# A down projection's additions and sample rows moved in their queues, and a keys' product placed between two groups of transposes

**Profile.** How to read it: one execution, slowest core, us unless ns; L and a number is a source line. 1 busy time by engine, 2 the same in 40 slices (tenths; PEclk the granted TensorE clock), 3 DMA queues, 4 the chain that set the end, 5 groups by cost and what they waited for, 6 DMA issues and landing times.

```text
span 2816.7 us, 58528 instructions
## 1 busy us (share of the span) xinstructions
PE 2676.5 (95%) x23168; PEld 2430.7 (86%) x23168; DVE 1820.8 (65%) x2996; ACT 1340.7 (48%) x2520; POOL 141.9 (5%) x248
## 2 busy tenths in 40 slices
PE   6999998999999999899998999998989999999998
PEld 6998898999999778799997666666989999998787
DVE  4333328888888788633114777775259888887785
ACT  5363216555544434524215777775065545544342
POOL 0000000000000120000011000000000000000210
PEclk9999999999999999999999999999999999999999
DMA  4122212222222885322456777767122222226873
GB/s 150 58 68 69 77 53 72 84 68 76 83 68 94 284 267 186 126 76 85 131 168 225 247 243 242 248 226 252 47 79 69 83 68 76 83 69 227 277 243 119
DMA packets 244835, 385.06 MB, mean 137 GB/s; under 512 B 16200, under 2 KB 144734, under 8 KB 244652
## 3 DMA queue, kind: packets, MB, share of 16 engines
q1 hardware_dynamic: 209776, 283.10, 31.5%
q0 software_dynamic: 25536, 90.69, 9.2%
q10 hardware_dynamic: 9340, 8.66, 1.0%
HBM read 309.74 MB, written 72.64 MB: 136 GB/s over the span
## 4 chain that ended last, share of the span: by engine, by line
PE 82%; DVE 6%; ACT 5%; issue 4%; DMA 3%; SPq 0%; POOL 0%; ACTq 0%; DVEq 0%; POOLq 0%
PE ps L415 21%; PE ps L416 21%; PE ps L417 20%; PE ps L1313 2%; PE ps L1393 2%; PE ps L1385 2%; PE ps L1325 2%; PE ps L1411 2%; PE ps L1357 2%; PE ps L424 1%; PE ps L541 1%; PE ps L425 1%; DMA d_raw<-in_w_down_dram 1%; ACT k_t L1467 1%; DVE t_lo L1986 1%
## 5 line engine op out<-in xcount | busy, mean ns | idle before, releaser
L415 PE MATMUL ps<-w_hi,act_hi 128*128 128x256 f32 x1600 | 461.5, 288 | 6.4 <-ACT stage L768 1.7
L417 PE MATMUL ps<-w_hi,act_lo 128*128 128x256 f32 x1600 | 454.7, 284 | 0.0
L416 PE MATMUL ps<-w_lo,act_hi 128*128 128x256 f32 x1600 | 454.5, 284 | 0.0
L415 PE MATMUL ps<-t_hi,wa_hi 128*128 128x272 f32 x1408 | 405.9, 288 | 2.1 <-DVE up_u L2118 1.3
L416 PE MATMUL ps<-t_lo,wa_hi 128*128 128x272 f32 x1408 | 405.6, 288 | 0.0
L417 PE MATMUL ps<-t_hi,wa_lo 128*128 128x272 f32 x1408 | 404.3, 287 | 0.0
L415 PEld LDWEIGHTS ps<-w_hi,act_hi 128*128 128x128 f32 x1600 | 306.2, 191 | 16.9 <-issue 10.1
L415 PE MATMUL ps<-b_hi,wa_hi 128*128 128x272 f32 x1056 | 306.8, 291 | 11.5 <-ACT b_sum L1964 7.5
L416 PEld LDWEIGHTS ps<-w_lo,act_hi 128*128 128x128 f32 x1600 | 307.1, 192 | 0.0
L417 PEld LDWEIGHTS ps<-w_hi,act_lo 128*128 128x128 f32 x1600 | 306.7, 192 | 0.0
L416 PE MATMUL ps<-b_lo,wa_hi 128*128 128x272 f32 x1056 | 306.3, 290 | 0.0
(11 more groups left out here) (363 smaller groups left out, 5382.0 us busy)
## 6 DMA issues: line engine op xcount, KB each, us to landing
pk_raw<-in_cache_sb_k_dram SPq DMA_DIRECT2D x128, 384.0 KB, 3.6
w_raw<-in_w_up_dram SPq DMA_DIRECT2D x88, 512.0 KB, 4.9
d_raw<-in_w_down_dram SPq DMA_DIRECT2D x154, 256.0 KB, 3.6
gated<-g_out POOLq DMA_DIRECT2D x44, 544.0 KB, 3.0
gt<-gated SPq DMA_DIRECT2D x44, 288.0 KB, 4.4
pv_hi<-in_cache_sb_v_dram SPq DMA_DIRECT2D x32, 384.0 KB, 4.2
pv_lo<-in_cache_sb_v_dram SPq DMA_DIRECT2D x32, 384.0 KB, 4.1
pv_raw<-in_cache_sb_v_dram SPq DMA_DIRECT2D x32, 384.0 KB, 4.9
```

The lines of the kernel that those rows point to most:

```text
L415: pe.matmul(out, ahi, bhi, start=first, stop=False, **kw)
L416: pe.matmul(out, ahi, blo, start=False, stop=False, **kw)
L417: return pe.matmul(out, alo, bhi, start=False, stop=last, **kw)
```

**Timings so far.**

| what | before |
|---|---|
| median of 3 runs | 2814.93 us (2812.3 to 2821.67) |
| profiled execution, its own time | 2818.38 us |
| its span in the trace | 2816.7 us |
| PE busy | 2676.5 us, 95% of the span |
| DVE busy | 1820.8 us, 65% |
| ACT busy | 1340.7 us, 48% |
| chain that ended last, on PE | 82% |
| DMA over the span | 137 GB/s |

**Task.**

```python
for i in range(DEPTH):                                   # DEPTH = 2
    hp = rms_norm(xp, norm_mix[i])                       # 1024 prompt rows
    hs = rms_norm(xs, norm_mix[i])                       # 64 sample rows
    mkp, mvp = mem_kv(mem_prompt, norm_mem[i], w_mem_kv[i], mem_k_norm[i])   # 256 memory rows: keys and values
    ...                                                  # mixer, cross-attention, x = x + [...] @ w_out[i]
    up = rms_norm(x, norm_ffn[i]) @ w_up[i]              # 2 x 2816 columns
    conv = cb + sum(cw[j] * ext[:, j:j + T] for j in range(3))
    x = x + (silu(conv[..., :2816]) * conv[..., 2816:]) @ w_down[i]          # the down phase: 2816 -> 1024
```

**Modification.** It has three parts. DVE's additions of a slot stand ahead of the splits of the fourth step (k = 3) of the following slot, where they stood ahead of the fifth's (k = 4). In a slot's first step PE does the sample rows' two products behind the four row blocks, where they stood ahead. At the change of layer, the split of the first `w_mem_kv` unit and the turning of x group 0 come ahead of the norms of groups 1 and 2 on ACT and DVE, and PE multiplies the memory by that unit (`pe_kv(pe, l, 0)`) between the turning of group 0 and of groups 1 and 2. `sq_n` is another place for the squares that nobody reads.

```diff
@@ -268,6 +268,7 @@
         t2, t4, b22 = (Pair(n, phase0 + i * TB_SIZE, HK * HT) for i, n in enumerate(("t2", "t4", "b22")))
         TB = [b11, t1, t2, b21, t3, t4, b22]
         b21_sum = sb_at("b21_sum", [P, HK, HT], b22.at)
+        sq_n = sb_at("sq_n", [P, D], phase0 + 3 * TB_SIZE - size([P, 2, P]) - size([P, D]))
         diag2 = sb_at("diag2", [P, 2, P], act_hi_at + 4 * TB_SIZE)
         r = Region(phase0 + 3 * TB_SIZE)
         past_t = r("past_t", [P, NB, 2, 2 * NFT])
@@ -2311,13 +2312,17 @@
             U = NFT * (l + 1)
             E = ND * l
             pe.wait_ge(st_lo, NSTEP * l + s + 1)
-            if DN_X[n] is not None:
+
+            def sample_rows():
                 if k == 0:
                     if n == 0:
                         pe.wait_ge(part_ok, NPART * (U - 1) + PART_C21)
                     else:
                         pe.wait_ge(dn_ev, E + (0, 2, 0, 0, 0, 19, 23)[n])
-                last = mm2(pe, ps[:, DN_X[n], :], gs[e][:, :], dh[e][:, :], dl[e][:, :], k == 0, k == KH - 1)
+                return mm2(pe, ps[:, DN_X[n], :], gs[e][:, :], dh[e][:, :], dl[e][:, :], k == 0, k == KH - 1)
+
+            if DN_X[n] is not None and k:
+                last = sample_rows()
                 if k == KH - 1:
                     last.then_inc(dn_mm, 1)
             for b in range(4):
@@ -2348,8 +2353,10 @@
                            DN_NEW[n] and k == 0, k == KH - 1, skip_group_check=True)
                 if k == KH - 1:
                     last.then_inc(dn_mm, 1)
-                elif b == 3:
+                elif b == 3 and (k or DN_X[n] is None):
                     last.then_inc(st_pe, 1)
+            if DN_X[n] is not None and k == 0:
+                sample_rows().then_inc(st_pe, 1)
 
         DN_C = [[(4, 0)], [(4, 0)], [(0, 512), (0, 0)], [(0, 0)], [(0, 0)], [(0, 512)], [(4, 512)]]
 
@@ -2561,9 +2568,10 @@
                 act_norm(act, c, xt, GROUPS[0], lambda e, t: x_ready(e, t, 1, False), dump=sq_junk)
                 step_done(act, l, NSTEP - 1)
                 act_turn(act, c, mem_hi, [0, 1], KT, 40, False)
+                split_hi(act, kv0[1], kv0[1] % 2)
+                act_turn(act, c, act_hi, GROUPS[0], KT, 8, False)
                 for group in GROUPS[1:]:
-                    act_norm(act, c, xt, group, lambda e, t: x_ready(e, t, 1, False), dump=sq_junk)
-                split_hi(act, kv0[1], kv0[1] % 2)
+                    act_norm(act, c, xt, group, lambda e, t: x_ready(e, t, 1, False), dump=sq_n)
 
         def dve_ffn(dve, c, l):
             V = NFT * l
@@ -2650,7 +2658,7 @@
             dve_step(dve, l, 4)
             dve_gate(dve, U, False)
             for s in range(5, NSTEP):
-                if s % KH == 4:
+                if s % KH == 3 and s > KH:
                     dve_drain(dve, l, s // KH - 1)
                 dve_step(dve, l, s)
             if l == 0:
@@ -2659,6 +2667,8 @@
             dve_drain(dve, l, 6)
             if l == 0:
                 dve_turn(dve, c, mem_hi, mem_lo, [0, 1], KT, 40, False)
+                split_lo(dve, kv0[1], kv0[1] % 2)
+                dve_turn(dve, c, act_hi, act_lo, GROUPS[0], KT, 8, False)
 
         TAILS = [("p", 0, 2 * 2 * NFT)] + [("s", r0, nr) for r0, nr in ROWCH]
 
@@ -2811,7 +2821,8 @@
                     for group in GROUPS[1:]:
                         act_turn(act, c, act_hi, group, KT, 0, False)
                 else:
-                    act_turn_x(act, c, 8 * l)
+                    for group in GROUPS[1:]:
+                        act_turn(act, c, act_hi, group, KT, 8 * l, False)
                 act_kv(act, c, l)
                 act_in(act, c, l)
                 if l == 0:
@@ -2846,8 +2857,7 @@
                 else:
                     for group in GROUPS[1:]:
                         dve_diags(dve, c, group)
-                    split_lo(dve, kv0[l], kv0[l] % 2)
-                    for group in GROUPS:
+                    for group in GROUPS[1:]:
                         dve_turn(dve, c, act_hi, act_lo, group, KT, 8 * l, False)
                 dve_kv(dve, c, l)
                 dve_in(dve, c, l)
@@ -2871,9 +2881,12 @@
 
                     pe.wait_ge(dn_ev, ND - 4)
                     pe_mem(pe, c, l)
-                    pe_norm_x(pe, c)
-                    pe.wait_ge(turn_lo, c.turn)
+                    mem_turned = c.turn
+                    pe_norm_x(pe, c, GROUPS[:1])
+                    pe.wait_ge(turn_lo, mem_turned)
+                    pe.wait_ge(dn_ev, ND)
                     pe_kv(pe, l, 0)
+                    pe_norm_x(pe, c, GROUPS[1:])
                 else:
                     pe_norm_x(pe, c, GROUPS[:1])
                     pe_taps(pe)
```

**Forecast.** PE, busy 95%, was taken as the bound, with 24 us of waits at slot passages. Gains of 32.4 less 10.7 given back and 1.8 for clock, plus 2.0 at the change of layer, make 21.9: 2814.93 to 2793 us, range 2776 to 2806.

**Outcome.** New time over old: 0.994, so faster.

The changed kernel takes **2800.28 us** (median of 7, 2795.05 to 2806.01) where the one before takes 2814.93 (7 runs beside it): a ratio of **0.994, 95% interval 0.9927 to 0.9953**, or 13 to 21 us less. Predicted were 2793 us and 21.9 us less, with a range of 2776 to 2806; the forecast's own range, 2786 to 2796, is missed. The profiled execution takes 2799.39 (span 2797.7).

What follows compares the result with a forecast made beforehand.

Steps and rivals of the forecast that it cites:

- The waits removed: Down phases, passages from slot 0 to 1 and 1 to 2, both layers: gains of 6.6, 8.1, 8.1 and 4.9 us.
- the passage into slot 1: Slot 0 to 1: PE waits only some .6 us for the sample rows' bank; gains 6.6 us, in layer 1 8.1.
- slot 1 to 2: DVE's additions stood behind a sum idle 3.78 us for step 26's load; freed from it, gains 8.1 and 4.9 us.
- What is given back: Slots 2 and 3: PE catches up with the loads and waits 4.0 us before step 36; 5.7 and 5.0 us lost.
- I take 2.71, PE's own pitch, from 28 on: DVE's pace per step from step 28, in us, taken in place of 2.76 read from steps 38 to 45.
- The slower rival: Slots 2 to 4 run at the loads' round trip; break-even 3.23 us a step, slower by over 0.3% above 3.36; chance 0.04.
- 1.8 for one of two layers: Loss in us to a lower PE clock after the new wait before step 36; bounds 0 and 3.6.
- DVE's chain does not move: Rival: PE only takes up its lead at step 45; gain 4.9 + 4.0 + 4.7 + 2.0 = 15.6 us, 2799.3; chance 0.22.
- Slots 4 to 6: Passages from slot 4 to 5 and 5 to 6: additions done in time, 4.7 us gained.
- The change of layer: The weights' chain, begun by ACT's second split, starts the next layer 2.0 us earlier; bounds -1.5 and +6.5.
- the right signs named: Waits for x under 2 us, clock 1.00, new dl wait before step 36, next layer's product 2 us nearer group 1's turns.
- the signs of a wrong forecast: PE waits for dl in slot 1, step 36 comes without a wait, or the second keys' unit sets the next layer's start.

Runs made afterwards that it cites:

- e7: The kernel before, with POOL's stores of steps 22 to 27 issued in turn with its loads 16 to 21 of gt: 2811.82 us, ratio 0.9987.
- e5: The changed kernel, with the four loads of x[0..3] issued at SP's step 25 in place of steps 24, 26, 28, 30: 2803.48 us, ratio 0.9950.
- e12: e10 with eight buffers for the second block (d_two) in slots 2 and 3 in place of four: 2777.90 us, ratio 0.9847 to the kernel before.
- e3: The changed kernel, with POOL's stores of steps 22 to 27 issued in turn with its loads 16 to 21 of gt: 2786.05 us, ratio 0.9881.
- e10: The changed kernel, with POOL's stores early, slot 2's additions spread over steps 39 to 42, second unit split ahead of the turns: 2776.44 us, ratio 0.9855.
- e6: The changed kernel, with the second memory unit's splits on ACT and DVE ahead of the turns of groups 1 and 2: 2794.34 us, ratio 0.9916.

**Why the prediction was right, and where its sizes were off.**

**The waits removed.** It had 6.6 + 8.1 + 8.1 + 4.9 = 27.7 us up to step 23. Measured are 13.4 in layer 0 and 11.3 in layer 1, 24.7 (before, another .4 us of layer 1's lower clock lay behind step 23, and counts there). The mechanism is as told: the additions come early and the clock stays at 1.00 in both first passages. Short by 1.8 is the passage into slot 1 (5.7 and 7.2 for 6.6 and 8.1): PE stands 1.2 us in each layer before block 2, for slot 0's sample rows, and not the .6. For slot 1 to 2 the cause told was one of two: e7 shows that the ring of operand buffers would have held the additions without the load, for 3 us in each layer. The move of a step cures both, so the size held (7.7 and 4.1 for 8.1 and 4.9).

**What is given back** is the step that failed in size: 12.5 us forecast with the clock, 16.0 measured (8.7 in layer 0, 7.3 in layer 1 between steps 23 and 45). The place is right: layer 0's splits of step 28 end 89.8 us behind step 0, for 89.2 forecast (1006.1 less 916.91), PE catches up with the loads, and slot 2's eight additions stop it before step 36, by 3.1 and 3.7 us beyond PE's pitch for the 4.0 forecast. Two sizes were off. First, "I take 2.71, PE's own pitch, from 28 on": the splits of 28 to 35 came every 3.03 and 2.95 us, and PE lost 3.9 us in layer 0 by shorter waits ahead of step 36, for 1.7 forecast (1.3 in layer 1). The 2.76 from which that was taken stands in slots 3 and 4. There the changed kernel has 2.75 and 2.82, though its lead is less, so the pace was read rightly and does not hold in slot 2, where e5 and e12 give a part of the excess to the loads of x and to the round trip of four buffers. The slower rival, that this round trip becomes the pace, thus came in part, below its break-even of 3.23. Second, the clock: 1.8 for one of two layers was taken, and both stops were followed by 1.2 GHz: step 36 took 4.26 and 5.28 us for 2.72, a loss of 4.1.

That the loads of steps 26 on would stay where they were, since they hang on POOL's stores, was right and the heart of it: DVE's wait for step 26's block ended at 995.48 before and at 992.82 after, with a start of the phase 2.3 us earlier. e3 shows that it was POOL's order, and that the time given back was there to be had. No limit of the transfers forced the give-back: e10 comes to 28.9 of the 32.4 us.

**The number belongs to a rival.** "DVE's chain does not move" (chance 0.22) gives 15.6 us and 2799.3, the traces give 15.6 and the runs 2800.28. DVE's splits of step 45 in both layers, and PE's start on it in layer 1 (layer 0's, 1058.43, stands above), tell the two apart:

```profile
1054.33 0.68 DVE L2303 TENSOR_TENSOR dl<-d_two,dh 128x512 fp32r<-128x512 f32 x1
...
2688.92 0.69 DVE L2303 TENSOR_TENSOR dl<-d_two,dh 128x512 fp32r<-128x512 f32 x1
```

```profile
2693.51 0.39 PE L416 MATMUL ps<-dh,gh 128*128 128x512 f32 x1
```

Counted from step 0, these splits end 3.2 and 3.8 us earlier than before: up to step 25 the chain had moved by .3 and .7 only, and then the additions no longer stood in it at that place. PE's gain at step 45, 4.7 and 3.9 us, is this and 1.5 and .1 of its lead; by the rival all of it, 4.9 and 4.0, is lead. So the chain did move, and that the rival's number came is a coincidence: the mechanism was the forecast's, with more given back.

The Trainium skill (DMA: Bandwidth & Descriptors, Anatomy of one DMA — SWDGE (gpsimd) path) fits one transfer that GpSimd issues by 2.0 us and its bytes over 436 GB/s, 2.6 us for 256 KB. By it, with SP's loads taken as the same, an estimate, a load, the sum and a store would come to some 6 us, 1.5 a step with four buffers, and the round trip could not be the pace. Here many are under way together, and this trace disagrees: median times from issue to landing from 985 to 1002 in the changed kernel are

```profile
wd_s<-d_two POOLq DMA_DIRECT2D x7, 256.0 KB, 5.1
...
d_two<-in_w_down_dram SPq DMA_DIRECT2D x5, 256.0 KB, 4.7
```

With a sum of .7 and the issues that makes 11 us, 2.8 a step; step 30's load follows step 26's by 11.78, 2.95 a step. The Trainium skill's other figure, weighed in the prediction, 358 GB/s to HBM (DMA: Bandwidth & Descriptors, Specifications), is passed at the passages into slot 1: 391 and 386 GB/s over 3.3 us.

**Slots 4 to 6:** 4.7 forecast, 2.74 and 2.72 from step 45 to 76 measured, 5.5.

**The change of layer:** 2.0 forecast, 1.5 measured. ACT's second split starts 34.18 us behind step 76 (1186.47 less 1152.29) in place of 35.77, 1.6 earlier for the 2.0. That the chain of weights decides, not the 8.16 us wait, is shown by e6 from the other side. The wait for the second unit, 4.8 us long, costs nothing, as forecast: PE is through with that unit 2.1 us ahead of the start, and waits for the weights.

**The sum:** 24.7 - 16.0 + 5.5 + 1.5 = 15.6 (15.7 by these rounded terms) for 27.7 - 12.5 + 4.7 + 2.0 = 21.9. Of the right signs named, two came short: the waits for x fell to 2.4, not under 2, and the next layer's first product is as far from group 1's first high part as before (23.4 us, 23.3 before); it is that high part that comes 1.6 us earlier behind step 76. The others came, and the signs of a wrong forecast did not.

**What to carry to other kernels.**

When a wait is removed early in a pipeline, ask what the engine runs into with its new lead: here half of the gain was lost to a store that waited in another engine's queue behind loads that nobody needed yet, and to a block of additions that the old delay had covered. A pace read in two slots need not hold in the next, where other transfers run beside it; count the round trip of a buffer (load, use, store, next load, over the number of buffers). Two edits need not add up: the sample rows' place gave nothing alone and 2.8 and 4.8 us by step 23 beside the additions, POOL's order 3.8 us before the change and 9.6 behind it.
